# Encoder layer on one core: first stage's loads and splits reordered, dilated keys copied by residue class, zero blocks written in pieces, one barrier per seam

## What was changed

In the modulation stage GpSimd makes 4 of the 16 low parts, VectorE starts its 12 before the rows of the modulation vector are added, and the transfers of the next stage's inputs are issued after all `w_in` chunks. In the dilated stage the transposed keys are also written, by four more ScalarE copies per head, into tiles ordered by residue class, from which the far scores read their keys with unit stride (the queries are still read with stride 4); a head's first transposes no longer wait for the low part; q and k of the prompt heads have buffers for two pairs of heads instead of four, so their loads are spread over the heads; the zeros are written in six pieces. Stages hand their semaphores to a list that is cleared when the next block begins, with no barrier of its own.

```diff
     def release(self):
-        if self.owned:
-            self.nc.clear_and_free_semaphores(self.owned)
-            self.nc.all_engine_barrier()
+        self.retired.extend(self.owned)
+    def block(self):
+        self.clear_retired()
+        return self.ctx.enter_context(self.nc.Block())
...
+    ON_POOL, ROW_AT = (1, 4, 7, 10), 6
+    ON_DVE = [n for n in range(NWC) if n not in ON_POOL]
...
+        def split_low(eng, n, made):
+            k, half = divmod(n, 2)
+            cols = slice(half * WHALF, (half + 1) * WHALF)
+            eng.wait_ge(hi_ready, n + 1)
+            eng.tensor_tensor(w_lo[:, k, cols], ring[:, (NC + n) % NR, :], w_hi[:, k, cols].bitcast(F32), ALU.subtract).then_inc(made, 1)
...
-                        sp.wait_ge(lo_ready, n - NR - NC + 1)
+                        sp.wait_ge(lo_ready, ON_DVE.index(n - NR - NC) + 1)
...
-                if n == NC + NWC - 6:
-
-                    sp.wait_ge(row_stored, 32)
-                    first.load_tiles(sp, x_all, rope_tab, qn_g, kn_g)
-                    first.load_mods(sp, mods, 0)
+            sp.wait_ge(row_stored, 32)
+            first.load_tiles(sp, x_all, rope_tab, qn_g, kn_g)
+            first.load_mods(sp, mods, 0)
...
+            for i, n in enumerate(ON_POOL):
+                if i == 2:
+                    pool.wait_ge(scaled, 1)
+                    pool.dma_start(mods[:, 1, :], row[:, 1, :]).then_inc(row_stored, 16)
+                split_low(pool, n, pool_lo)
...
+        def far_copy(h, i):
+            what, t0, w = turns(i)
+            dst = (far_k, far_l)[what][:, h % 2, :, t0 * P // 4:(t0 + w) * P // 4]
+            return dst, gp[(NGR * h + i) % 2][:, 0:w * P].rearrange("p (m c) -> p c m", c=4)
...
-            for hp in range(1, HP):
-                load_heads(hp)
-            sp.wait_ge(zeros_made, 1)
-            sp.dma_start(y_dram[NE * P:NBLK * P, :].rearrange("(p b) (r d) -> p (b r) d", p=P, d=WIN),
-                         zeros[:].unsqueeze(1).to_broadcast([P, NOV * D // WIN, WIN])).then_inc(zeros_stored, 16)
+            load_heads(1)
             for h in range(NHA):
                 b = h % 2
+                if h in (1, 3):
+                    load_heads(2 + h // 2)
...
+                if 1 <= h < NHA - 1:
+                    if h == 1:
+                        sp.wait_ge(zeros_made, 1)
+                    first, end = NE + (h - 1) * NOV // (NHA - 2), NE + h * NOV // (NHA - 2)
+                    sp.dma_start(y_dram[first * P:end * P, :].rearrange("(p b) (r d) -> p (b r) d", p=P, d=WIN),
+                                 zeros[:].unsqueeze(1).to_broadcast([P, (end - first) * D // WIN, WIN])).then_inc(zeros_stored, 16)
...
+                if t0 < NT0:
+                    act.copy(*far_copy(h, i))
...
-                pe.wait_ge(q_lo if what == 2 else k_lo, h + 1)
+                pe.wait_ge(q_lo if what == 2 else k_lo if what else k_hi, h + 1)
...
-                        rows, keys = slice(g * 512 + c, (g + 1) * 512, 4), slice(PAD + c, PAD + S0, 4)
+                        rows = slice(g * 512 + c, (g + 1) * 512, 4)
+                        hi, lo = far_k[:, b, c, :], far_l[:, b, c, :]
                     out = sc[n % 2][:, x * WIN:(x + 1) * WIN]
-                    pe.matmul(out, qT[:, b, rows], kT[:, b, keys], start=True, stop=False)
-                    mm = pe.matmul(out, qT[:, b, rows], kL[:, b, keys], start=False, stop=True)
+                    pe.matmul(out, qT[:, b, rows], hi, start=True, stop=False)
+                    mm = pe.matmul(out, qT[:, b, rows], lo, start=False, stop=True)
```

More of the change, by code:

```diff
@@ L82, with __init__, clear_retired @@
 class Memory:
-    def __init__(self, nc, ctx, prefix):
-        self.nc, self.ctx, self.prefix, self.owned = nc, ctx, prefix, []
+    def __init__(self, nc, ctx, prefix, retired):
+        self.nc, self.ctx, self.prefix, self.owned, self.retired = nc, ctx, prefix, [], retired
         ctx.callback(self.release)
     def release(self):
-        if self.owned:
-            self.nc.clear_and_free_semaphores(self.owned)
-            self.nc.all_engine_barrier()
+        self.retired.extend(self.owned)
+    def block(self):
+        self.clear_retired()
+        return self.ctx.enter_context(self.nc.Block())
+    def clear_retired(self):
+        if self.retired:
+            self.nc.clear_and_free_semaphores(self.retired)
+            self.retired.clear()
     def sb(self, name, shape, dt=F32):
@@ L113, in make_identity, with stage_modulation @@
                       pattern=[[-1, P]], channel_multiplier=1).then_inc(sem, 1)
-def stage_modulation(nc, w_hi, w_lo, cT, first, x_all, c_all, w_ada, b_ada, ln1_g, w_in, rope_tab, qn_g, kn_g, mods):
+def stage_modulation(nc, retired, w_hi, w_lo, cT, first, x_all, c_all, w_ada, b_ada, ln1_g, w_in, rope_tab, qn_g, kn_g, mods):
     NR = 10
@@ L131, in stage_modulation @@
         names = ("c_loaded", "silued", "id_made", "cT_ready", "cT_copied", "ring_used", "hi_ready", "lo_ready", "row_ready",
-                 "scaled", "norm_w_loaded", "row_stored", "pad_made")
+                 "scaled", "norm_w_loaded", "row_stored", "pad_made", "pool_lo")
         (c_loaded, silued, id_made, cT_ready, cT_copied, ring_used, hi_ready, lo_ready, row_ready,
-         scaled, norm_w_loaded, row_stored, pad_made) = (m.sem(n) for n in names)
+         scaled, norm_w_loaded, row_stored, pad_made, pool_lo) = (m.sem(n) for n in names)
         ring_loaded = m.sems("ring_loaded", NR)
         bias_loaded = m.sems("bias_loaded", 2)
-        block = ctx.enter_context(nc.Block())
+        def split_low(eng, n, made):
[3 more added lines that the diff above has]
+            eng.tensor_tensor(w_lo[:, k, cols], ring[:, (NC + n) % NR, :], w_hi[:, k, cols].bitcast(F32), ALU.subtract).then_inc(made, 1)
+        block = m.block()
         @block.sync
@@ L146, in _ @@
                         sp.wait_ge(ring_used, n - NR + 1)
+                    elif n - NR - NC in ON_POOL:
+                        sp.wait_ge(pool_lo, ON_POOL.index(n - NR - NC) + 1)
                     else:
-                        sp.wait_ge(lo_ready, n - NR - NC + 1)
+                        sp.wait_ge(lo_ready, ON_DVE.index(n - NR - NC) + 1)
                 k, v = (n % KC, n // KC) if n < NC else divmod(n - NC, 2)
@@ L189, in _ @@
             dve.tensor_copy(cT[:, 0:2 * KC], pc[:, 0:2 * KC]).then_inc(cT_copied, 1)
[L191 to L203, removed]
+            for n in ON_DVE:
+                if n in (0, ROW_AT):
+                    v = n // ROW_AT
+                    dve.wait_ge(ring_used, (v + 1) * KC)
+                    dve.wait_ge(bias_loaded[v], 16)
+                    dve.tensor_tensor(row[:, v, :], row[:, v, :], pm[v][:], ALU.add).then_inc(row_ready, 1)
+                if n == ROW_AT:
+                    dve.wait_ge(row_ready, 2)
+                    dve.wait_ge(norm_w_loaded, 16)
+                    dve.scalar_tensor_tensor(out=row[:, 1, :], in0=row[:, 1, :], scalar=1.0, in1=norm_w[:], op0=ALU.add, op1=ALU.mult
+                                             ).then_inc(scaled, 1)
+                split_low(dve, n, lo_ready)
         @block.tensor
@@ L240, in load_mods, with stage_projection @@
         sp.dma_start(self.a1[:], mods[s, 1, :].unsqueeze(0).to_broadcast([P, D])).then_inc(self.mods_loaded, 16)
-def stage_projection(nc, w_hi, w_lo, cT, first, x_all, mods, rope_tab, w_ada, b_ada, w_adaf, b_adaf, ln2_g, lnf_g, q_dram, k_dram, v_dram):
+def stage_projection(nc, retired, w_hi, w_lo, cT, first, x_all, mods, rope_tab, w_ada, b_ada, w_adaf, b_adaf, ln2_g, lnf_g, q_dram, k_dram, v_dram):
     CW, KS, NR = 256, 4, 2
     with ExitStack() as ctx:
-        m = Memory(nc, ctx, "prj")
+        m = Memory(nc, ctx, "prj", retired)
         x, rope, a1, sh1, gqk = first.x, first.rope, first.a1, first.sh1, first.gqk
@@ L635, in stage_dilated @@
     with ExitStack() as ctx:
-        m = Memory(nc, ctx, "dil")
-        rows = ahead.raw[:].rearrange("p s d -> p (s d)")
-        q, k = (rows[:, i * NT * WA:(i + 1) * NT * WA].rearrange("p (t n) -> p t n", n=WA) for i in range(2))
+        m = Memory(nc, ctx, "dil", retired)
+        flat = ahead.raw[:].rearrange("p s d -> p (s d)")
+        sizes = (NT * 2 * P, NT * 2 * P, 7 * WIN, WIN, (NT0 + 1) * VA)
+        q, k, counts, zeros, v_near = (flat[:, sum(sizes[:i]):sum(sizes[:i + 1])] for i in range(len(sizes)))
+        q, k = (z.rearrange("p (t n) -> p t n", n=2 * P) for z in (q, k))
+        counts, v_near = counts.rearrange("p (n w) -> p n w", w=WIN), v_near.rearrange("p (t h d) -> p t h d", h=NHA, d=VW)
+        far_k, far_l = m.sb("far_k", [P, 2, 4, WIN], F32R), m.sb("far_l", [P, 2, 4, WIN], F32R)
         parts_k = m.sb("parts_k", [P, 2, NT, 4, HD], F32R)
@@ L641, in stage_dilated @@
         qT, kT, kL = m.sb("qT", [P, 2, T], F32R), m.sb("kT", [P, 2, KW], F32R), m.sb("kL", [P, 2, KW], F32R)
-        v_near, v_far, v_sam = m.sb("v_near", [P, NT0 + 1, NHA, VW]), m.sb("v_far", [P, NT0, NHA, VW]), m.sb("v_sam", [P, 2, NHA, VW])
```

(65 more changed lines are left out.)

32 lines of the change are left out of this document (13 added, 19 removed).

## The program it belongs to

```python
DILATED_PATTERNS = ((128, 1), (512, 4), (2048, 16))
mod = jnp.dot(jax.nn.silu(c), w_ada) + b_ada
h = rmsnorm(x, ln1_g) * (1 + sc1) + sh1
proj = jnp.dot(h, w_in)
qa, ka, va, qb, kb, vb = jnp.split(proj, SPLITS, axis=-1)
...
s = jnp.einsum('bnqrhd,bnkrhd->bnrhqk', qb, kb) * (Dh ** -0.5)   # dilated_branch: r = key index modulo the dilation
s = jnp.where(valid[None, :, None, None], s, NEG)
```

## The kernel as it stood

| what | value |
|---|---|
| median of 3 runs | 1692.65 us |
| the profiled execution's own time | 1696.27 us |
| its span | 1694.5 us |
| PE busy | 1516.5 us (89%) |
| DVE busy | 1180.4 us (70%) |
| ACT busy | 903.6 us (53%) |
| POOL busy | 280.9 us (17%) |
| granted TensorE clock, mean over the span | 0.938 |

### Its profile

The page is one execution under the profiler, slowest core; times in us unless marked ns, Lnnn a source line. Parts: engine busy times, 40 slices in busy tenths (PEclk is TensorE's granted clock), DMA queues, the critical chain, the costliest instruction groups (busy, mean ns, idle before and its releaser), DMA issues. The chain is left out here.

```text
span 1694.5 us, 24978 instructions
## 1 busy us (share of the span) xinstructions
PE 1516.5 (89%) x8102; PEld 1236.7 (73%) x8102; DVE 1180.4 (70%) x1931; ACT 903.6 (53%) x1362; POOL 280.9 (17%) x323
## 2 busy tenths in 40 slices
PE   7399999969899899999799827999999999999964
PEld 1277877759899787878688716888888888888731
DVE  1556666645566587888444456898898898898838
ACT  3212121136466587777322106788788788788721
POOL 0001010121011134343000011111111111110043
PEclk9699999978899899999899958999999999999977
DMA  9443545359411511220223275999999999999665
GB/s 350 170 154 126 168 151 190 127 174 347 102 36 30 164 69 58 70 70 32 91 111 112 92 280 191 370 403 407 408 403 403 408 401 407 407 401 403 252 232 226
DMA packets 172854, 381.14 MB, mean 225 GB/s; under 512 B 34152, under 2 KB 85720, under 8 KB 172772
## 3 DMA queue, kind: packets, MB, share of 16 engines
q1 hardware_dynamic: 160084, 334.42, 54.3%
q0 software_dynamic: 7648, 27.31, 4.3%
q10 hardware_dynamic: 5040, 18.35, 2.8%
HBM read 320.80 MB, written 59.24 MB: 224 GB/s over the span
## 5 line engine op out<-in xcount | busy, mean ns | idle before, releaser
L2119 DVE TENSOR_TENSOR exp_w_lo<-ahead_raw,exp_w_hi 128x1024 fp32r<-128x1024 f32 x376 | 438.1, 1220 | 52.3 <-ACT exp_w_hi L2055 47.9
L2055 ACT CAST exp_w_hi<-ahead_raw 128x1024 fp32r<-128x1024 f32 x376 | 367.7, 1050 | 52.1 <-PEq L93 29.6
L588 PE MATMUL prj_pp<-in_w_hi,prj_hT_hi 128*128 128x512 f32 (+1 forms) x400 | 151.3, 378 | 2.4 <-DVE prj_hT_lo L469 2.4
L588 PE MATMUL prj_pp<-in_w_lo,prj_hT_hi 128*128 128x512 f32 (+1 forms) x400 | 148.7, 372 | 0.0
L588 PE MATMUL prj_pp<-in_w_hi,prj_hT_lo 128*128 128x512 f32 (+1 forms) x400 | 148.1, 370 | 0.0
L875 DVE CUSTOM_DVE_ANT_0 dil_s<-dil_sc,ahead_raw 128x256 f32<-128x256 f32 x144 | 55.4, 422 | 86.4 <-PE dil_sc L955 76.7
L2197 PE MATMUL exp_pa<-exp_w_hi,exp_xT_hi 128*128 128x512 f32 x256 | 104.5, 408 | 5.0 <-DVE exp_xT_lo L2123 5.0
L1248 DVE CUSTOM_DVE_ANT_0 gqa_s<-gqa_sc,gqa_zero 128x1024 f32<-128x1024 f32 (+1 forms) x80 | 83.8, 1058 | 34.4 <-PE gqa_sc L1356 25.7
L2016 POOL COPY exp_rows<-route_tokens 128x1 int32 (+1 forms) x30 | 34.2, 1142 | 443.0 <-PE exp_txp L2181 443.0
L2197 PE MATMUL exp_pb<-exp_w_hi,exp_xT_hi 128*128 128x512 f32 x256 | 102.0, 398 | 3.8 <-DVE exp_w_lo L2119 3.8
L2197 PE MATMUL exp_pa<-exp_w_hi,exp_xT_lo 128*128 128x512 f32 x256 | 102.0, 398 | 0.0
(11 more groups left out here) (313 smaller groups left out, 3519.9 us busy)
## 6 DMA issues: line engine op xcount, KB each, us to landing
ahead_raw<-in_w SPq DMA_DIRECT2D x376, 512.0 KB, 6.1
prj_ring<-in_w_ada SPq DMA_DIRECT2D x32, 512.0 KB, 4.7
y<-exp_y ACTq DMA_DIRECT2D x32, 512.0 KB
y<-ahead_raw SPq DMA_DIRECT2D x1, 9728.0 KB, 32.9
mod_ring<-in_w_in SPq DMA_DIRECT2D x16, 576.0 KB, 5.7
mod_ring<-in_w_ada SPq DMA_DIRECT2D x16, 512.0 KB, 8.1
prj_ring<-in_w_adaf SPq DMA_DIRECT2D x16, 512.0 KB, 4.5
in_x<-in_x_all SPq DMA_DIRECT2D x10, 512.0 KB, 4.3
```

What stands on the lines that cost most here:

```text
L588: mm = pe.matmul(pp[PLACE_OF[t, n] % 4][:, 0:hi - lo], a[:, b, k, :], w[:, k, lo:hi], start=(k == 0 and w is w_hi and a is hT_hi), stop=(k ...
L2055: act.copy(w_hi[:, to, :], src).then_inc(hi_done, 1)
L2119: dve.tensor_tensor(w_lo[:, to, :], raw_at(e, c)[0], w_hi[:, to, :].bitcast(F32), ALU.subtract).then_inc(lo_done, 1)
```

## Expected

In the dilated stage PE issues almost without gaps, so its matmuls were taken to set the pace. Gains of 8 + 11 + 8 + 1.5 + 3 = 31.5 us gave 1661 us, range 1649 to 1673.

## On the chip

The edit saved 1.1% of the run time.

The kernel after takes 1676.14 us (median of 11 runs, 1669.25 to 1685.27) against 1692.65 us before (11 runs, 1691.09 to 1699.05): 16.5 us less by the medians, ratio 0.9893 with a 95% interval of 0.9877 to 0.9908. The time differs more from run to run than before. It goes with the clock: the run of 1669.25 us had a mean granted clock of 0.947, the run of 1685.27 us one of 0.937.

What follows compares the result with a forecast made beforehand.

Steps and rivals of the forecast that it cites:

- First stage: Modulation stage: w_in chunks issued before the next stage's inputs, last cast near 49 us, vector work from 57.5; 8 us off.
- Far keys with unit stride: Dilated stage: unit-stride keys save about 0.21 of 0.31 us per far step, times 64 steps: 13.5 us.
- ScalarE's copies: Dilated stage: four more copies of about 0.5 us per head give back 0.3 us per head, 2.5 us.
- The wait for the near store: Dilated stage: zeros in pieces remove PE's 7.0 us wait and a stretch at the lower clock, 8 us.
- The sample values: Dilated stage: the first values' wait for v_sam gives 1.5 us.
- Seams: Between stages: some ten barriers less, at about 0.3 us each by estimate, 3 us.
- the way to a slower kernel: Dilated stage: strided PSUM copies make ScalarE the pace, 48 us more, ending near 1705 us; slower had chance 0.02.

## Afterwards

### Why the prediction was wrong: the way was right, two terms were not

The whole kernel became 16.5 us faster (ratio 0.9893, 0.9877 to 0.9908); 31.5 us had been forecast, with a chance of 0.95 for faster. The direction was right and the size was half. The measured gain is made of three parts, each measured by itself in the kernel before: the first stage's order alone gives 6.9 us (1687.48 against 1694.40 us), the whole new dilated stage alone 11.3 us (1683.06 us), the seams alone 3.7 us (1690.45 against 1694.19 us). Together these are 21.9 us. In ratios they sum to 1.3% and the whole measures 1.07%; the intervals (about 0.3 points for the sum, 0.15 for the whole) cover that difference, so it is not explained here. What fell short is the dilated stage, where 20.5 us had been forecast (11 for the keys, 8 for one wait, 1.5 for another).

**First stage: right in time, by a partly other path.** The claim was that with all `w_in` chunks ahead of the next stage's inputs, the projection's vector work starts near 57.5 us and 8 us fall away. It starts at 57.77 us, the first projection matmul moves from 72.42 to 64.83 us, and the part alone is worth 6.9 us. The inputs landed as forecast, the last of them at 56.8 us. The chunks came later than forecast: four casts between 35.7 and 41.8 us had each waited 0.4 to 1.2 us for their chunk, so that the last cast ran from 50.42 to 51.57 us and not near 49, and the last low part was done only at 55.1 us, for a reason told in the last section. It is this low part, by the end of the stage's block, that let the projection's first vector work begin; that both paths end within about 1 us of each other is luck.

**Far keys with unit stride: the mis-sized term.** The step was: the second far matmul holds PE 0.24 us, one in a sample step 0.12, the queries stay strided, so about 0.21 of a step's extra 0.31 us belongs to the keys; 64 steps give 13.5 us, 11 after the 2.5 us that ScalarE's copies take. That comparison changed two things at once, since a sample step has keys and queries in order. With the keys in order and the queries still at stride 4 the far matmuls hold PE 0.24 and 0.23 us; with the queries in order and the keys at stride 4, 0.21 and 0.24 us; with both in order 0.11 and 0.12 us. Either operand at stride 4 is enough to hold the pair, as if the weight load and the streamed operand were two limits side by side and not a sum. The weight loads show one of the two: of strided queries they take 0.31 us, before and after, and of queries in order 0.19. This stood in the trace of the kernel before. The change removed only the other limit: 0.09 us of scores per step, 0.75 us per head, 6 us in all, from which 1.9 us go at the head of the stage (below), so about 4 us in place of 11. The other 0.23 us per step stays until the queries are put in order too; with them read in order, which gives other scores, the dilated stage was 9.6 us shorter. By the Trainium skill ("SBUF — State Buffer", section "Door 1: The DMA port swizzle", its note on cachelines) the buffer has 16-byte lines and an access that crosses to a new line pays; a stride of four 32-bit elements does so at every element, and the traces agree, for each of the two operands. The same note gives four 32-bit elements as how far one can stride for free; at a stride of exactly four these runs show it is not free.

**The wait for the near store: right mechanism, gain given back.** The claim was that TensorE's 7.0 us wait goes and 8 us with it. It went: the steps around it had cost 9.6 us in the trace of before (5.4 us in a trace where the wait was 2.4 us long, with the same stage and only the seams changed). But the same reordering made a new wait that the prediction doesn't have. The queries for the next stage share the buffers of the last pair of heads, so their load, issued 50 us before its use until now, is issued about 6 us before it, behind four stores and a 1.6 MB piece of the zeros. ScalarE waits 2.9 us for it, TensorE 2.8 us, and with the low clock behind it the steps there last 4.4 us longer in one trace of the kernel after and 7.6 us in another. The loads and zeros without the new keys measured 1692.23 against 1694.40 us (ratio 0.9990, 0.9976 to 1.0003): nearly nothing of the 8 us was left. Issuing this one load a head earlier removed the wait and the low clock in that stretch (337 matmuls from 500 to 540 us in place of 275); its median was 1673.05 us beside 1676.41 us on the same chip, with intervals that overlap. This was readable in the diff: the prediction followed every wait that goes, and not the new place of each load against its first use.

**The sample values: a small term that hardly came.** 1.5 us were forecast for TensorE's wait for the first values of the sample tokens. It went from 1.7 us to 1.3 in one trace after and 1.1 in the other, so about 0.5 us came.

**Seams: right.** Ten barriers at about 0.3 us, 3 us, were forecast; the seams alone gave 3.7 us.

**ScalarE's copies: right in size, wrong in place.** Four more copies per head of about 0.6 us each did not set the pace of the steps, and the way to a slower kernel did not come. The forecast gave back 0.3 us per head at the step after a head's splits; that step became only 0.05 us longer, 0.4 us in all. But before the first scores nothing hides the copies: with the loads and zeros changed alone the first scores came 8.49 us after the first key cast, with the copies added 10.39. These 1.9 us and the 0.4 make 2.3 us, beside 2.5 forecast. (For the slower kernel 48 us more than 1661 us would be 1709, not 1705; nothing hangs on it.)

**The sum.** Of the forecast 31.5 us, about 7 are missing in the keys (4 in place of 11), 4.4 to 7.6 in the new wait with its low clock, and 1 each in the first stage and the sample values. On the other side the old wait's steps gave 1.6 us more than forecast in the trace, the earlier first transposes 1.1 and the seams 0.7. This leaves 18 to 21.5 us, by differences of traces, where 16.5 were measured. The last 2 to 5 us are not placed. The old wait, if it is often nearer 2.4 than 7 us, would account for up to 4 of them; that is not shown. The spread of the kernel after stands beside it: it has runs from 1669 to 1685 us at mean clocks of 0.948 down to 0.937, and the slowest of its executions that left a trace took 1673.4 us. The traces show that the low clock behind a wait can differ, also in the first steps of the dilated stage: the first nine steps sum to 24.4 us in both traces of the kernel after and to 30.2 with the one load issued a head earlier, and with the old stage to 26.8, 27.4 and 31.0 us in three traces.

### What to carry to other kernels

A reading "this operand's stride costs x" needs a comparison in which only that operand differs; where weights load beside the streaming operand, putting one in order gives little until the other is in order too (here 0.09 of 0.31 us per step). The weight loads have rows of their own, and their 0.31 us beside 0.19 told it before any run. Work added to an engine with slack still costs its full time where the others have nothing to do, as at the head of a stage (here 1.9 us). When loads are moved or buffers shared, write down for each load when it is issued and when it is first used, the unmoved ones behind them in the same queue too: a removed wait of 7 us was mostly paid back by a load that went from 50 us ahead of its use to 6. And price a wait on TensorE with the steps behind it at the lower clock: here a wait of about 3 us cost 4.4 us in one trace and 7.6 in another. Look at the wait in more than one trace before it is priced: the old one was 7.0, 7.1 and 2.4 us long.

### What the runs showed of the hardware that was not expected

The length of the low clock behind one and the same wait varies. After the wait of about 3 us the granted clock was 0.93 over 520:540 us in one trace of the kernel after and 0.75 in the other, at waits of 2.8 and 3.2 us. PE worked without a gap there (20.00 of 20 us busy in both), at half speed (1.2 GHz) for about 3 us in the first and about 10 us in the second. In the Trainium skill, "TensorE: Matmul & The Clock Gate" (section "What's actually happening") calls the number of matmuls at the low clock at a kernel's start run-variable, and puts the penalty at under 1% of a typical span. The traces agree with the first, and show it behind a wait in the middle of a kernel too; the 3 us by which two traces differ at this one place are 0.2%, and there are several such places.

Four of VectorE's twelve subtractions became slower while GpSimd did its four. The rows of the subtraction line after (duration ns min/median/max), where the same operation before took 1337 to 1359 ns in all 16 cases:

```profile
L153 DVE TENSOR_TENSOR in_w_lo<-mod_ring,in_w_hi x12: 1339/1346/3775, 27.4 to 53.7; 128x1152 fp32r<-128x1152 f32 x12
L153 POOL TENSOR_TENSOR in_w_lo<-mod_ring,in_w_hi x4: 2629/3518/4198, 28.9 to 45.1; 128x1152 fp32r<-128x1152 f32 x4
```

While GpSimd worked from 40.9 to 48.8 us, two of VectorE's took 3.31 and 3.77 us and it fell behind the casts: its last low part ended at 55.1 us, 3.5 us after the last cast, where 1.35 would do. The low parts thus ended about 2 us later than they could. The projection's first vector work, at 57.77 us, could have come only about 1 us earlier, since its last input landed at 56.8 us. This is read from the trace alone, a kernel without GpSimd's share was not run. The Trainium skill ("GPSIMD Engine Reference", the table of specifications) names contention of GpSimd with VectorE instructions that have two inputs in SBUF, which these are. The durations agree for the most part: all four slow ones ran beside one of GpSimd's, though not every one that did was slow: that at 41.27 us took 1.34 us.
